# A four-part end of the context's experts among the next rows' dots, and ten dots ahead of the latents' first attention step

### Which function is being tuned?

```python
def trunk_layer(x, mod, lp, layer_idx, ctx):
    sh1, sc1, g1, sh2, sc2, g2 = jnp.split(mod, 6, axis=-1)
    ...
    y = merge_branches((ya, yb, yc, yd), gates, lp['w_branch'], lp['w_out'])
    x = layer_norm(ALPHA * x + g1 * y, lp['ln_g'][0], lp['ln_b'][0])
    h2 = x * (1.0 + sc2) + sh2
    f = peer_ffn(h2, lp['peer_wq'], lp['peer_keys'], lp['peer_u'], lp['peer_v'])
    x = layer_norm(ALPHA * x + g2 * f, lp['ln_g'][1], lp['ln_b'][1])
...
    def one(args):
        xb, eb, gb = args
        a = jax.nn.gelu(jnp.einsum('nkd,nd->nk', u[eb], xb), approximate=False)
        return jnp.einsum('nk,nkd->nd', gb * a, v[eb])
```

### What does the change do?

The end `f` of an expert tile has four segments in place of three: the old second one is cut behind the residual, LayerNorm's statistics join the scaling by ln_g, and the addition of ln_b stands alone. At the context's ends (stages 0 and 2) 18 of the next tile's `u` segments (36 dots) stand ahead of the last segment or beside it, in place of 8 (16 dots) ahead of all three: 8, then `f` 0, 3, `f` 1, 3, `f` 2, 3, `f` 3, 1. The latents' first attention step `A` 0 is placed only after `u` 16 of the context beside it; `u` 12 already came after `prep`, so that segments 12 to 16, ten dots, come between the two.

```diff
@@ -211,6 +211,7 @@
 PICK_STEPS = 10
 STEP = 2
 STEPS = PICKS // STEP
+ENDS = 4
 LEAD = 48 // STEP
 
 
@@ -288,7 +289,8 @@
     if kind == "g":
         return ((0.2, 0.0, 0.9, 0.0, 0.0), (0.0, 0.8, 0.0, 0.0, 0.0))[seg[3]]
     assert kind == "f"
-    return ((0.0, 0.7, 0.0, 0.0, 0.7), (2.6, 8.4, 0.0, 0.0, 9.0), (3.4, 2.8, 0.0, 0.0, 4.0))[seg[3]]
+    return ((0.0, 0.7, 0.0, 0.0, 0.7), (2.6, 4.2, 0.0, 0.0, 5.0), (1.7, 5.6, 0.0, 0.0, 5.6),
+            (1.7, 1.4, 0.0, 0.0, 2.0))[seg[3]]
 
 
 
@@ -363,14 +365,16 @@
             c += [("f", s, t, 0)]
             for i in range(STEPS - LEAD, STEPS):
                 c += [("u", s, t + 1, i)]
-                c += {STEPS - LEAD + 1: [("f", s, t, 1)], STEPS - LEAD + 5: [("f", s, t, 2)]}.get(i, [])
+                c += {STEPS - LEAD + 1: [("f", s, t, 1)], STEPS - LEAD + 4: [("f", s, t, 2)],
+                      STEPS - LEAD + 7: [("f", s, t, 3)]}.get(i, [])
         else:
-            c += [("v", s, t, i) for i in range(STEPS)] + [("f", s, t, i) for i in range(3)]
+            c += [("v", s, t, i) for i in range(STEPS)] + [("f", s, t, i) for i in range(ENDS)]
     return c
 
 
 
-ROWS_BEFORE_END = {0: 8, 1: 3, 2: 8}
+ROWS_BEFORE_END = {0: 18, 1: 3, 2: 18}
+ROWS_IN_END = (3, 3, 3, 1)
 
 
 def all_expert_segments():
@@ -379,9 +383,16 @@
     for s in range(STAGES):
         some = expert_segments(s)
         n = ROWS_BEFORE_END.get(s, 0)
-        c += some[ROWS_BEFORE_END.get(s - 1, 0):len(some) - 3]
-        c += expert_segments(s + 1)[:n] if n else []
-        c += some[len(some) - 3:]
+        c += some[ROWS_BEFORE_END.get(s - 1, 0):len(some) - ENDS]
+        ahead, ends = expert_segments(s + 1)[:n] if n else [], some[len(some) - ENDS:]
+        if s % 2 == 0:
+
+            at = [n - sum(ROWS_IN_END[k:]) for k in range(ENDS)]
+            for k in range(ENDS):
+                c += ahead[at[k - 1] if k else 0:at[k]] + [ends[k]]
+            c += ahead[at[-1]:]
+        else:
+            c += ahead + ends
     return c
 
 
@@ -412,10 +423,11 @@
         out["v", s, t0, 0] = [("q", s, tiles(s)[-1], 3)]
         if s % 2:
             out['u', s - 1, 0, 12] = [('prep', s)]
+            out["A", s, 0] = [("u", s - 1, 0, 16)]
             out["A", s, FILL_FROM] = [("pick", s - 1, 0, last_step)]
         if s >= 2:
             for t in tiles(s):
-                out["x", s, t] = [("f", s - 2, t, 2)] + ([("pick", s - 1, 1, last_step)] if t == 0 else [])
+                out["x", s, t] = [("f", s - 2, t, ENDS - 1)] + ([("pick", s - 1, 1, last_step)] if t == 0 else [])
         if s:
             last = tiles(s - 1)[-1]
             out["out", s, 0, t0] = [("pick", s - 1, last, last_step)]
@@ -609,8 +621,8 @@
         return [("coefT", s, t)] + [("vsum", s, t, hf) for hf in range(2)]
     if kind == "f" and seg[3] == 1:
         return [("turn", s, t)] + [("bc", s, t, "g2", hf) for hf in range(2)]
-    if kind == "f" and seg[3] == 2:
-        return [("bc", s, t, name, hf) for name in ("ln_g1", "ln_b1") for hf in range(2)]
+    if kind == "f" and seg[3] >= 2:
+        return [("bc", s, t, ("ln_g1", "ln_b1")[seg[3] - 2], hf) for hf in range(2)]
     return []
 
 
@@ -1420,8 +1432,8 @@
                     done(last, "turn", s, t)
                     for hf in range(2):
                         row_spread(s, t, "g2", hf)
-                    yield "f", s, t, 2
-                    for name in ("ln_g1", "ln_b1"):
+                    for k, name in enumerate(("ln_g1", "ln_b1")):
+                        yield "f", s, t, 2 + k
                         for hf in range(2):
                             row_spread(s, t, name, hf)
 
@@ -2424,9 +2436,10 @@
                     out = wait_filled(v, "turn", s, t)
                     empties(v, residual(s, t, bank[EXPERT_BANKS[0]], "g2", 0), "vsum", s, t, 0)
                     empties(v, residual(s, t, out, "g2", 1), "turn", s, t)
+                    yield "f", s, t, 2
                     standardize(x[:, t, :])
-                    yield "f", s, t, 2
                     scaled(s, t, "ln_g1", ALU.mult)
+                    yield "f", s, t, 3
                     scaled(s, t, "ln_b1", ALU.add)
                     v.sem_inc(sem("x_final"), 1)
```

### What does the profiler show before the change?

How to read it: one execution, slowest core, us unless ns; L and a number is a source line. 1 busy time by engine, 2 the same in 40 slices (tenths; PEclk the granted TensorE clock), 3 DMA queues, 4 the chain that set the end, 5 groups by cost and what they waited for, 6 DMA issues and landing times.

```text
span 3369.6 us, 40257 instructions
## 1 busy us (share of the span) xinstructions
PE 2549.3 (76%) x14508; PEld 1612.1 (48%) x14508; DVE 1871.7 (56%) x4856; ACT 477.0 (14%) x1270; POOL 1651.1 (49%) x1540
## 2 busy tenths in 40 slices
PE   7998799599987877877653879858998732666187
PEld 6797567468665756634010138646865530000011
DVE  1332868844276667573469247884318788645701
ACT  2422222321100222100000001232110010000000
POOL 0000247532443444345777763753245467777775
PEclk8899889799998888987667989989999776866599
DMA  9766899888998997889999987978899899999897
GB/s 356 291 235 245 349 392 386 297 298 347 395 383 328 379 407 303 325 340 383 408 349 399 409 321 282 395 289 327 350 394 388 327 386 366 406 408 408 330 409 313
DMA packets 280562, 1187.84 MB, mean 353 GB/s; under 512 B 33145, under 2 KB 36249, under 8 KB 235309
## 3 DMA queue, kind: packets, MB, share of 16 engines
q0 software_dynamic: 221184, 805.40, 61.9%
q1 hardware_dynamic: 51576, 369.79, 27.9%
q10 hardware_dynamic: 7604, 10.08, 0.8%
HBM read 1181.18 MB, written 3.94 MB: 352 GB/s over the span
## 4 chain that ended last, share of the span: by engine, by line
PE 38%; POOL 23%; DVE 17%; DMA 11%; issue 9%; ACT 2%; ACTq 0%; DVEq 0%; SPq 0%; POOLq 0%
POOL rows L2460 23%; PE bank L1084 8%; PE bank L1061 8%; DMA rows<-in_peer_u,picked 6%; PE bank L1357 4%; DVE rows L2391 4%; PE bank L1087 4%; PE bank L1399 3%; DMA rows<-in_peer_v,picked 3%; PE bank L1331 3%; DMA ring<-in_blocks 1%; PE bank L1008 1%; PE bank L1050 1%; PE bank L1018 1%; PE bank L1364 1%
## 5 line engine op out<-in xcount | busy, mean ns | idle before, releaser
L2460 POOL DMA_INDIRECT rows<-in_peer_u,picked x768 | 908.9, 1183 | 1035.3 <-DVE picked L2391 444.8
L2391 DVE CUSTOM_DVE_ANT_0 rows<-rows,h 128x1024 f32<-128x1024 f32 x768 | 920.4, 1224 | 499.4 <-DMA rows<-in_peer_u,picked 483.4
L2460 POOL DMA_INDIRECT rows<-in_peer_v,picked x768 | 742.1, 966 | 655.6 <-PE bank L1399 435.1
L1399 PE MATMUL bank<-rows,spread 128*32 128x512 f32 x3072 | 768.9, 692 | 250.9 <-DMA rows<-in_peer_v,picked 231.0
L1399 PEld LDWEIGHTS bank<-rows,spread 128*32 128x32 f32 x3072 | 107.7, 116 | 829.2 <-DMA rows<-in_peer_v,picked 678.3
L1061 PE MATMUL bank<-ring,hT 128*128 128x256 f32 x1920 | 462.6, 401 | 15.3 <-ACT hT L1495 8.9
L1061 PEld LDWEIGHTS bank<-ring,hT 128*128 128x128 f32 x1920 | 382.3, 203 | 75.6 <-ACT hT L1495 9.8
L1084 PEld LDWEIGHTS bank<-hT,ring 128*128 128x128 f32 x2944 | 359.7, 199 | 71.9 <-issue 71.0
L1084 PE MATMUL bank<-hT,ring 128*128 128x128 f32 x2944 | 381.2, 285 | 15.9 <-issue 10.7
L2032 DVE TENSOR_TENSOR arena<-bank,arena 128x128 f32<-128x128 f32 x192 | 55.9, 291 | 347.0 <-ACT arena L1553 340.0
L1459 ACT COPY arena<-bank 128x256 f32<-128x256 f32 (+3 forms) x314 | 122.0, 389 | 532.1 <-PE bank L1061 250.0
(11 more groups left out here) (252 smaller groups left out, 2271.1 us busy)
## 6 DMA issues: line engine op xcount, KB each, us to landing
ring<-in_blocks SPq DMA_DIRECT2D x326, 1024.0 KB, 8.7
rows<-in_blocks SPq DMA_DIRECT2D x22, 1024.0 KB, 8.0
rows<-in_peer_u,picked POOLq DMA_INDIRECT x768, 7.4
rows<-in_peer_v,picked POOLq DMA_INDIRECT x768, 7.5
arena<-in_keys ACTq DMA_DIRECT2D x4, 1024.0 KB, 8.5
out<-x SPq DMA_DIRECT2D x3, 512.0 KB, 7.1
states<-in_states ACTq DMA_DIRECT2D x2, 520.0 KB, 7.2
x<-in_x_sample SPq DMA_DIRECT2D x1, 1024.0 KB, 20.1
```

Of the source, the lines that this page charges most:

```text
L1399: last = pe.matmul(bank[EXPERT_BANKS[hf]][at:at + 32, :], spread_w[:, w0:w0 + 32], r[:, hf * 512:(hf + 1) * 512], start=c == 0, stop=c == 31)
L2391: row_used(v.tensor_tensor_reduce(out=r, in0=r, in1=h2[:, local(t), :], scale=1.0, scalar=0.0, op0=ALU.mult, op1=ALU.add, accum_out=act2[: ...
L2460: g.indirect_dma_start(row[m % ROWS], None, flat[kind], bass.IndirectOffsetOnAxis(ap=at, axis=0))\
```

### How fast was the old version?

| what | value |
|---|---|
| median of 3 runs | 3366.01 us |
| span of the profiled execution | 3369.6 us |
| TensorE busy (matmul) | 2549.3 us, 76% |
| VectorE busy | 1871.7 us, 56% |
| moved by DMA | 1187.84 MB, mean 353 GB/s |
| row gathers (software queue) | 805.40 MB, 61.9% of 16 engines' span |
| weight blocks and others (hardware queue q1) | 369.79 MB, 27.9% |
| DMA share in 460 to 480 us, around layer 0's latents' `prep` | 1.02, 418 GB/s |
| DMA share in 1700 to 1960 us | 0.99, 387 GB/s |
| DMA share in 2690 to 3340 us | 0.99, 388 GB/s |

### Faster or slower?

New time over old: 0.9966, so close to no change.

| | before | after |
|---|---|---|
| median of 17 runs | 3365.28 us | 3358.47 us |
| lowest to highest | 3350.5 to 3382.77 us | 3345.52 to 3368.19 us |
| span of the profiled execution | 3369.6 us | 3346.4 us |

The ratio is 0.9966, with a 95% interval of 0.9951 to 0.9982: a gain of 0.34%, some 6 to 16 us, where 28 had been forecast; 3358.47 us lies just above the range. The two profiled executions differ by 23.2 us because that of before was a long one and that of after a short one; sums from this pair are therefore not taken for the gain.

What follows compares the result with a forecast made beforehand. The DMA engines were taken to bound the kernel over most of its span. Idle time of 23 us at the ends and about 11 at layer 1's preparation, some 34, was counted as 28 us gained: 3338 us, range 3318 to 3358.

Steps and rivals of the forecast that it cites:

- a sum of two gains: DMA idle time filled at the context's ends, 23 us, and at layer 1's latents' preparation, about 11 us.
- The ends: Context's ends, both layers: six dots between the parts empty the ring, filling 13 + 10 = 23 us of DMA idle.
- That step: Context's ends: VectorE, waiting for rows just before, has room for the dots; 80% of the idle time counted, 23 us.
- the four stretches from which the 23 us were reckoned: Two 20 us stretches around each layer's context end, with 16.6 us and 12.8 us of DMA time idle.
- The ten dots: Layer 1's latents' preparation: ten dots ahead of the first attention step free ten buffers, filling about 11 us of DMA idle.
- some 6 of 34 us in all: Latents' attention, bound by TensorE, ends no earlier; gathers running ahead may wait for picks, so 28 us counted of 34.
- The other side: Dots in VectorE's order delay the latents' merges and first attention step, lengthening TensorE's chain: 3382 us; slower had chance 0.06.

### Why was the prediction wrong?

The direction was right and the size was not: the forecast was 3338 us, the kernel took 3358.47, with a ratio of 0.9966 (0.9951 to 0.9982).

That the direction was right is in part luck: the forecast was a sum of two gains, and neither part of the change gains anything by itself.

**Main cause.** What the context's end in four parts brings is decided by where it falls in the fixed order of VectorE and TensorE, beside the output projections and the LayerNorm of the latents' second tile; the split gains only in the right place. The four-part ends alone, which begin ahead of the last three merges of that tile, took 3367.52 us against 3367.49 before (ratio 0.9999). The same ends three segments earlier, ahead of the last six merges, took 3346.84 (0.9937). The whole change, which also has them ahead of six, took 3358.47 (0.9966), and with its ends three segments later, ahead of three, 3377.61 (1.0032). So the place is worth some 21 us either way, more than the whole measured gain. The split counts too: with the ten dots alone the end, still in three parts, stands ahead of six merges as well, VectorE makes no dot for 26 us there, and the kernel took 3371.61 (1.0013), 16 us more by the ratio than the whole change. The idle DMA time from the latents' picks (VectorE's choice of their expert rows) to the end of the attention of their second tile, both layers together, was 34 us before, 25 with the change, 36 with the four-part ends alone, 12 with these in the earlier place, 42 with the ten dots alone and 44 with the change's ends later, and the times follow it (one profiled execution each, in stretches chosen after the runs).

That the adjoining LayerNorms make the loss was read from the traces. GpSimd can gather only eight rows ahead of VectorE's dots, as the ring has eight buffers. With the four-part ends alone the two LayerNorms follow one another, and the gathers wait 19.17 us for a dot in

```profile
1094.82 1.68 POOL L2472 DMA_INDIRECT rows<-in_peer_u,picked  x1 [19.17 <-DVE picked L2402]
```

(GpSimd's timeline); in the earlier place dots stand between them. The moved ends shift other work by the same segments, and no run took the LayerNorms apart alone.

The Trainium skill ("PSUM — Partial Sum Buffer", section "Engine vs sequencer instructions") says that VectorE's queue is strictly first in, first out. The trace agrees: with the four-part ends alone VectorE waits 6.54 us for TensorE's projection, until 1069.05, while dots stand behind it.

**The ends.** Forecast were 23 us, 80% of the idle DMA time there, on the ground that VectorE had been waiting for rows just before the end and so had room. That step failed: the room is gone a few microseconds later, where VectorE must wait for the output projection and make two LayerNorms. In the four stretches from which the 23 us were reckoned the idle time did fall, by (0.28 + 0.42 + 0.08 + 0.38) x 20 = 23 us; but over the wider stretches from the picks on it fell by only 8 us, as idle time came up beside them, and with the four-part ends alone it didn't fall at all. The size was within reach, as the 21 us of the earlier place show, but the plan with 8 segments ahead doesn't put the end there by itself. In the change it does stand there, because the ten dots, through the planner, leave six merges in place of three behind the end's start. But part of that is taken back by the rows that wait for the picks: the DMA share from 1000 to 1020 us is 0.81 in place of 0.97, and from 2590 to 2610 it is 0.87 in place of 1.01, together (0.16 + 0.14) x 20 = 6 us.

**The ten dots.** Forecast were 11 us of idle DMA time filled. It was filled (at layer 1's preparation the share is 0.99 in place of 0.33) and on balance gave nothing: with the dots alone the kernel took 3371.61 us (ratio 1.0013, 0.9996 to 1.0029). In layer 1 the latents' first dot does come sooner with them, by 5 to 8 us in the traces, but this is lost again behind it. The rows that ran ahead wait for the picks of the next latents' tile, 13.12 us for the first dot in place of 4.72. That such a wait could come was foreseen; it was counted as some 6 of 34 us in all, and the whole term was lost. What the dots bring to the change is the place that they give to the end. With the end in the same place, and three more of the next tile's `u` segments ahead of it, the kernel is slower with the dots than without: ahead of six merges 0.9966 against 0.9937, ahead of three 1.0032 against 0.9999, some 10 and 11 us, each time with intervals that just overlap.

**What sets the time.** Up to the latents' picks it is mainly their attention: with 16 of 128 sum rows left out in each context layer the change took 3358.4 us, as with them; with half of the gates' contraction left out in the latents' first tile it took 3327.98, 27 us less by the ratio. Behind the picks the rows are what is late, and there the end stands; so a hole at the end costs about its length, and of one ahead of the picks little is won. This last is read from the traces and times above.

**The other side.** That the dots would lengthen the latents' chain and bring 3382 us did not happen in the change; the change with its ends three segments later, at 3377.61 us, shows that a wrong place in the order can cost time.

**Left open.** After, seven of 17 runs lie from 3345.52 to 3351.24 us and ten from 3356.73 to 3368.19. What parts them was not found. The profiled execution of the change is one of the seven. Nor is it known how the ten dots cost some 10 us behind the picks, or whether they do: with them alone the loss is 4 us, with -1 to 10 for its interval. No run had the three-part end in the early place without the dots.

### What carries over to other kernels?

When work is cut into parts to let another stream through, look at what the new places adjoin in each engine's order: the same parts, moved by three segments, were worth 0.63%, nothing, or a loss, and in the better place the uncut work, tried beside the ten dots, gained nothing either. Before counting idle DMA time as gain, ask what the data that then comes early will wait for next; leaving out some of that data altogether tells in one run whether it is late at all. And if a change's two halves are tested, test the place that one half gives to the other as well.

### What did the runs show of the hardware?

One thing had not been expected: the time of a gather's issue on GpSimd goes with what VectorE does beside it. In the kernel with the four-part ends alone, three segments earlier, GpSimd's issues beside dots made back to back (ten, from 1083.67 to 1095.22), and then without them:

```profile
1091.74 1.99 POOL L2472 DMA_INDIRECT rows<-in_peer_u,picked  x1 [0.30 <-issue]
...
1096.33 0.94 POOL L2472 DMA_INDIRECT rows<-in_peer_u,picked  x1 [0.30 <-issue]
```

Four issues in a row take 1.98 to 1.99 us beside these dots, and the next 0.94, once they have ended, so that with the 0.30 us between them a gather leaves every 2.29 us in place of 1.24. Over the whole of this trace, of 749 issues with no dot beside their first 0.94 us 712 took under 1.1 us, and of 176 with dots beside all of it 17. So the ring is refilled slowly just while VectorE catches up after a hole: beside the ten dots five gathers were issued, and VectorE then waited 4.40 us for a row. The Trainium skill ("SBUF — State Buffer", section "SBUF: two separate sides") tells of a pair of ports that VectorE and GpSimd share as an exclusive lock, which it says an operation of VectorE with two inputs from SBUF also takes against a GpSimd operation that reads SBUF. A dot has two such inputs, and a gather takes its row numbers from the tile `picked`. The rows above would agree, but no run here varied it, and that the ports are the cause is not shown.
